# The identity that each chunk-group inverse begins with: two GpSimd copies or two SyncE DMAs

## The chip, the cores and the metric

The kernel runs on all 8 cores of one Trainium2 chip, one prompt sequence and 16 samples a core, with no traffic between the cores. Time is device time of the slowest core: the median of 3 runs before the change is 1431.43 us (1431.42 to 1432.8).

## The reference, cut to what matters

One mixer layer: a normalised input is projected, goes through two branches, and the two are gated, merged and projected. Branch A is a short gated convolution; branch B is a gated delta rule over 2048 tokens, eight heads of 128.

```
a_mat = where(strict, einsum('bhncd,bhnsd->bhncs', kb, k) * decay, 0.0)
a_mat = a_mat + eye(C)
sol = triangular_solve(a_mat, rhs, lower=True, unit_diagonal=True)
u, w = sol[..., :dv], sol[..., dv:]
def step(S, xs):
    v_new = u_c - w_c S
    o = qd_c S + aqk_c v_new
    S = S * gl_c + kd_c^T v_new
```

The kernel computes this in chunks of 128 tokens (16 a head), and forms the inverse of the unit triangular matrix itself.

## The kernel before, in words

The program has four blocks with a barrier of all engines between them. The first three make the modulation, the normalised transposed input (`hT`) and the decay factors. The fourth, called the head block here (from L1015 on), does both branches for the prompt and the samples. The last (from L1787) does gates, merge and output.

In the head block each engine runs its own in-order list. The five lists come from one table, `ORDER`, made by `head_order()`: it describes every step with its engine, cost and the steps it follows, and `Plan.run` takes at each turn the step with the lowest score (earliest start, plus a weight for a ScalarE table load, minus a weight for the chain behind it). A changed cost, engine or predecessor of one step can move every later step on every engine.

The work of branch B is cut into *preps*, *scans* and *outs*. A prep (32 of them, numbered G) handles a group of 4 chunks of a head: transposes, decay, products, and then the inverse by doubling, levels 0 to 6. Two sets of buffers (`ZP`, by parity) hold its inner matrices and three sets (`ZR`) what the scans read. The inverse is held twice, as `ZP["D"]` and, transposed, `ZR["DT"]`. Both start as four identities side by side (`identb2`, 128x512 in bf16, 1 KB a partition). At level 0 VectorE overwrites half of D's columns under a mask (step D0, L1707), which waits for the identity; the later levels follow (L1711, L1715). The identity (step `init`, L1260 for D and L1261 for DT) may be written when the prep two before has done its last product with D and DT (step w, L1421) and the scans three groups before have done their last output (L1447).

A scan (128, one a chunk) is L1432/L1434, L1612, L1439, L1723, L1730, then L1446/L1447 for the output. The outs (32) end with a product on GpSimd (L1271) and a store by SyncE (L1048). Branch A ends with a product on GpSimd (L1231) and a store by SyncE (L1045). For the samples each head's state is loaded by SyncE (L1028), used and stored (L1041); VectorE adds to it in L1660, GpSimd scales it in L1150. L1469 is the ScalarE step on a head's sample projection that GpSimd's sample convolution (L1123 to L1133) waits for; after the eighth of these, GpSimd starts the weight loads for the last block (L1073 `w_gate`, L1142 `w_out_a`, later L1082 `w_out_b`). L63 is the table load that ScalarE does between functions of the sets "silu" and "exp". L1653 is one of three multiply-adds of a convolution on VectorE, L1114 the first tap on GpSimd. L1297 and L1359 are the projections on TensorE, L1860 the gate and merge products of the last block. L1478 and L1603 are ScalarE reads of PSUM that need no table.

Of the kernel before, what the change touches and what calls it, by code (L numbers as in the profile page):

```python
# [11 lines left out]
ALU = mybir.AluOpType  # L12
# [5 lines left out]
D = 1024  # L18
# [4 lines left out]
GC = 4  # L23
# [58 lines left out]
class Plan:  # L82
# [114 lines left out]
}  # L197
PORT = {"pool": ("t0", "init", "qg", "xo", "m", "sc", "cf", "km", "C", "eg", "so2", "xb", "pr"), "dve": ("t1", "t2", "t3", "Sb", "D0")}


def head_order():
# [150 lines left out]
    def preps(parity):  # L352
        for G in range(parity, NH * NG, 2):
            u = G // 2

            def k(n):
                return ("prep", G, n)
            old = [("scan", (G - 3) * GC + GC - 1, "o")] if G >= 3 else []
            last = [("prep", G - 2, "nw")] if G >= 2 else []
            yield st("pool", k("init"), 1.45, *last, *old)  # L360
# [14 lines left out]
            for l in range(7):  # L375
# [3 lines left out]
                if l == 0:  # L379
                    yield st("pe", k("dd0"), 0.14, k("P0"))  # L380
                    yield st("dve", k("D0"), 0.57, k("P0"), k("init"))
# [42 lines left out]
def build_nc():  # L424
# [30 lines left out]
    with st:  # L455
# [6 lines left out]
        def sem(name):  # L462
            return st.enter_context(nc.semaphore(name))

        def count(name, steps):
            return Count(nc, st, name, steps)
# [471 lines left out]
        g_p = [count(f"g_p{s}", "iD iT qg") for s in range(2)]  # L938
# [76 lines left out]
        with nc.Block() as block:  # L1015
            @block.sync
            def _(sp):
                sp.dma_start(out=tail_q_s_d[:, :, 0:2, :], in_=cbufq_d4[:, :, 1:3, :]).then_inc(s_tq, 16)
                sp.dma_start(out=tail_a_s_d[:, :, 0:1, :], in_=cbufa_d4[:, :, 1:2, :]).then_inc(s_tq, 16)
                for eng, kind, i, name, *more in ORDER:  # L1020
# [3 lines left out]
                    if kind == "S":  # L1024
# [14 lines left out]
                        else:  # L1039
                            sp.wait_ge(d_d.sem, d_d.at(i, "sa3"))  # L1040
                            sp.dma_start(out=S_s_d[:, i].rearrange("s d e -> d s e"), in_=Ss).then_inc(s_so, 16)  # L1041
                    elif kind == "A":
# [17 lines left out]
            def _(g_):  # L1060
# [29 lines left out]
                for eng, kind, i, name, *more in ORDER:  # L1090
# [162 lines left out]
                    elif kind == "prep":  # L1253
                        s, n, r = i % 2, i // 2, i % 3
                        if name == "init":
                            if n:
                                g_.wait_ge(p_p[s].sem, p_p[s].at(n - 1, "w"))
                            if i >= 3:
                                g_.wait_ge(p_s.sem, p_s.at((i - 3) * GC + GC - 1, "o"))
                            g_p[s].up(g_.tensor_copy(out=ZP[s]["D"], in_=identb2[:, :]), n, "iD")  # L1260
                            g_p[s].up(g_.tensor_copy(out=ZR[r]["DT"], in_=identb2[:, :]), n, "iT")  # L1261
                        else:
                            u, g0 = i // 2, i % 2 * GW
                            g_.wait_ge(a_p_[s].sem, a_p_[s].at(n, "eg"))
                            g_.wait_ge(a_c[0].sem, a_c[0].at(u, "silu"))
                            g_p[s].up(g_.tensor_tensor(out=ZR[r]["qg"], in0=ring[u % 3]["q"][:, g0:g0 + GW], in1=ZP[s]["EG"], op=ALU.mult), n, "qg")
# [364 lines left out]
            def _(dve):  # L1631
                for eng, kind, i, name, *more in ORDER:
# [48 lines left out]
                    elif kind == "prep":  # L1681
# [22 lines left out]
                        elif name == "D0":  # L1704
                            dve.wait_ge(A.sem, A.at(n, "P0"))
                            dve.wait_ge(g_p[s].sem, g_p[s].at(n, "iT"))
# [326 lines left out]
```

## Time and profile before

The profiled execution took 1436.2 us, with a span of 1434.6 us on its slowest core, core 6; the runs without profile have a median of 1431.43 us.

| stage of core 6 (us from the span's start) | length | what it is |
|---|---|---|
| 0 to 256.5 | 256.5 | first three blocks, and the wait for the first `w_bra` |
| 256.5 to 1128.3 | 871.8 | head block |
| 1128.3 to 1434.6 | 306.3 | gates, merge, output |

| engine | busy us | share of the span |
|---|---|---|
| PE | 1143.7 | 80% |
| DVE | 790.8 | 55% |
| ACT | 748.4 | 52% |
| POOL | 443.1 | 31% |

The page's chain that ended last reaches back only to 1128.3 us, the barrier. Inside the head block one reads the stages (busy time of each engine in a stretch), the waits of each engine, and the order of time at the places of interest. Shares of busy time say what an added microsecond may meet there, not what it costs.

### The profile page before, as it was taken

The page shows a single profiled execution, that of the slowest core. Times are in us where ns is not written, and L with a number is a line of the kernel's source. Part 1 is how long each engine was busy: PE and PEld are TensorE (multiplying, and loading weights), DVE is VectorE, ACT ScalarE, POOL GpSimd, SP SyncE. Part 2 cuts the span into 40 slices and gives each one's busy share as a digit, 9 for nine tenths or more (in the row PEclk, how much of TensorE's full clock was granted, in tenths as well). Part 3 has the DMA queues.
Part 4 walks back from the last instruction along what each step waited for, and adds up shares of the span by engine and source line. Part 5 has one row for each costly group of instructions (what it writes and reads, how often), then busy time and mean ns, then how long its engine had stood idle before and what let it go on. Part 6 is the DMA issues. An engine that isn't in the chain of part 4 may idle for free. (4 is left out here: it accounts for less than half of the span.)

```text
span 1434.6 us, 29284 instructions; the slowest of 8 cores (1413.5 to 1434.6 us)
## 1 busy us (share of the span) xinstructions
PE 1143.7 (80%) x9032; PEld 627.2 (44%) x9032; DVE 790.8 (55%) x1483; ACT 748.4 (52%) x1622; POOL 443.1 (31%) x722
## 2 busy tenths in 40 slices
PE   1412242699999999999898989999986599999997
PEld 1112221245555555555555555655644245444442
DVE  0133334167887888976777767767763012333334
ACT  1034431157887788876675757676673112333332
POOL 1000001124445344453544543462543111111110
PEclk9955555899999999999899989998886699999999
DMA  7632211620403102112050323213069812131113
GB/s 149 109 90 74 74 19 24 114 38 9 71 11 57 31 19 49 32 40 71 19 117 13 82 47 79 70 32 81 15 134 172 230 34 76 59 118 59 59 59 147
DMA packets 59941, 99.82 MB, mean 70 GB/s; under 512 B 13816, under 2 KB 39960, under 8 KB 56208
## 3 DMA queue, kind: packets, MB, share of 16 engines
q0 software_dynamic: 10352, 33.97, 14.9%
q1 hardware_dynamic: 49440, 63.98, 14.3%
q8 instruction: 79, 1.29, 0.4%
q14 instruction: 70, 0.57, 0.1%
HBM read 105.24 MB, written 27.11 MB: 92 GB/s over the span
## 5 line engine op out<-in xcount | busy, mean ns | idle before, releaser
L1359 PE MATMUL ps_B<-sb_hT,sb_arena 128*128 128x512 bf16 x1024 | 270.7, 391 | 28.3 <-DMA sb_arena<-w_bra 16.3
L1297 PE MATMUL ps_B<-sb_hT,sb_wt 128*128 128x512 bf16 x1024 | 269.6, 388 | 3.5 <-ACT sb_arena L1478 1.6
L1653 DVE SCALAR_TENSOR_TENSOR sb_arena<-sb_arena,sb_vecs 128x1024 f32<-128x1024 f32 x144 | 195.9, 1363 | 11.0 <-POOL sb_arena L1114 9.2
L63 ACT ACT_TABLE_LOAD x113 | 145.0, 1283 | 52.8 <-PE ps_B L1860 21.0
L1860 PE MATMUL ps_B<-sb_hT,sb_arena 128*128 128x512 bf16 (+1 forms) x640 | 127.9, 343 | 21.0 <-PEq L1015 18.9
L1359 PEld LDWEIGHTS ps_B<-sb_hT,sb_arena 128*128 128x128 bf16 x1024 | 90.3, 99 | 122.4 <-issue 49.8
L1915 DVE TENSOR_TENSOR sb_arena<-ps_B,sb_arena 128x512 f32<-128x512 f32 (+1 forms) x66 | 44.8, 678 | 151.0 <-PE ps_B L1860 151.0
L1297 PEld LDWEIGHTS ps_B<-sb_hT,sb_wt 128*128 128x128 bf16 x1024 | 89.4, 99 | 85.3 <-issue 14.6
L1603 ACT ACTIVATE sb_arena<-ps_B 128x256 bf16<-128x256 f32 x224 | 87.7, 397 | 49.3 <-PE ps_B L1406 48.1
L1892 ACT ACTIVATE sb_arena<-ps_B 128x512 bf16<-128x512 f32 (+1 forms) x66 | 38.8, 587 | 129.3 <-PE ps_B L1860 129.2
L726 PE MATMUL ps_B<-sb_ident,sb_arena 128*128 128x128 f32 x128 | 31.0, 424 | 93.4 <-DVE sb_arena L701 93.4
L1711 DVE CAST_PREDICATED sb_arena<-sb_mkb,ps_B 128x256 bf16<-128x256 uint16 x160 | 69.1, 432 | 55.7 <-PE ps_B L1416 55.0
L1860 PEld LDWEIGHTS ps_B<-sb_hT,sb_arena 128*128 128x128 bf16 x640 | 53.8, 98 | 84.6 <-issue 25.7
L1829 POOL TENSOR_TENSOR sb_hT<-sb_arena 128x512 bf16<-128x512 f32 x24 | 30.5, 1270 | 180.9 <-DVE sb_arena L1915 180.9
L1715 DVE CAST_PREDICATED sb_arena<-sb_mkb,ps_B 128x256 bf16<-128x256 uint16 x192 | 82.6, 431 | 2.1 <-PE ps_B L1416 1.8
L1114 POOL TENSOR_SCALAR sb_arena<-sb_arena,sb_vecs 128x1024 f32<-128x1024 f32 x48 | 57.0, 1188 | 75.4 <-ACT sb_arena L1478 69.6
L1478 ACT ACTIVATE sb_arena<-ps_B 128x512 f32<-128x512 f32 x96 | 57.7, 602 | 39.6 <-PE ps_B L1297 38.7
L1723 DVE SCALAR_TENSOR_TENSOR sb_arena<-sb_arena,sb_egl,ps_B 128x128 f32<-128x128 f32 x120 | 41.4, 345 | 62.0 <-PE ps_B L1439 60.5
L726 PEld LDWEIGHTS ps_B<-sb_ident,sb_arena 128*128 128x128 f32 x128 | 25.1, 223 | 99.5 <-issue 99.5
L1860 PE MATMUL ps_B<-sb_arena,sb_wt 128*128 128x512 bf16 x256 | 62.4, 386 | 0.0
L1406 PE MATMUL ps_B<-sb_arena 128*128 128x64 bf16 x768 | 55.5, 196 | 7.7 <-DVE sb_arena L1715 7.2
L1860 PE MATMUL ps_B<-sb_arena 128*128 128x512 bf16 x256 | 61.0, 380 | 0.0
(268 smaller groups left out, 2301.8 us busy)
## 6 DMA issues: line engine op xcount, KB each, us to landing
sb_arena<-xp SPq DMA_DIRECT2D x32, 512.0 KB, 3.9
sb_wt<-w_head POOLq DMA_DIRECT2D x8, 1024.0 KB, 8.9
sb_arena<-w_bra POOLq DMA_DIRECT2D x32, 256.0 KB, 4.6
S_s<-sb_arena SPq DMA_DIRECT2D x8, 1024.0 KB, 6.4
y_p<-sb_arena SPq DMA_DIRECT2D x16, 512.0 KB, 2.9
sb_wt<-ada_w POOLq DMA_DIRECT2D x6, 1024.0 KB, 12.4
za_scratch<-sb_arena SPq DMA_DIRECT2D x32, 128.0 KB, 2.3
xbs_scratch<-sb_arena SPq DMA_DIRECT2D x32, 128.0 KB, 1.9
```

The costliest lines, as they stand in the source:

```text
L63: self.act.preload_act_table_set(self.SETS[name])
L726: ins = pe.transpose(out=B[2 + half][:, kk * 128:(kk + 1) * 128], in_=xh[i % 2][:, k * 128:(k + 1) * 128], identity=ident[:])
L1114: g_c[j].up(g_.tensor_scalar(out=accs[n % 2], in0=pres[j][:, 0:HW], scalar1=vecs[:, V_CB + ch:V_CB + ch + 1], scalar2=0.0, op0=ALU.mult, o ...
L1297: ins = pe.matmul(out=B[0][:, :], lhsT=wt[:, k, j * 128:(j + 1) * 128], rhs=hT[:, k, t0:t0 + 512], start=(k == 0), stop=(k == 7))
L1359: ins = pe.matmul(out=B[1][:, :], lhsT=wA[:, j, k, :], rhs=hT[:, k, t0:t0 + 512], start=(k == 0), stop=(k == 7))
L1406: ins = pe.matmul(out=half(X[:, sh], l), lhsT=z["U"][:, sl], rhs=rhs, start=True, stop=True)
L1478: a_e.up(act.activation(out=pres[j][:, 3 + nb * 512:515 + nb * 512], in_=B[0][:, :], func=AF.Copy), u, f"e{j}{nb}")
L1603: A.up(act.activation(out=even(z["P"], l), in_=half(X[:, 0:256], l), func=AF.Copy, scale=-1.0), n, name)
L1653: d_c[j].up(dve.scalar_tensor_tensor(out=acc, in0=pres[j][:, t:t + HW], scalar=vecs[:, V_CB + t * 24 + ch:V_CB + t * 24 + ch + 1], in1=acc ...
L1711: V.up(dve.copy_predicated(out=even4(z["D"], l), mask=mask4(mkDu, l), data=half4(Y[:, 0:256], l)), n, name)
L1715: V.up(dve.copy_predicated(out=odd4(R["DT"], l), mask=mask4(mkTu, l), data=half4(Y[:, 256:512], l)), n, name)
L1860: ins = pe.matmul(out=out, lhsT=lhs[:, k, :], rhs=rhs[:, k, :], start=(k == 0), stop=(k == 7))
```

## The change

The two copies of `init` go from GpSimd to two DMAs of SyncE, which read `identb2` and write D and DT. SyncE waits for the two conditions that GpSimd waited for. A semaphore for each parity (`s_eye`) counts 16 for each DMA, and D0 waits for 32 a prep in place of the GpSimd counter. In the description, `init` becomes a step of SyncE with a DMA step behind it, and it no longer holds the port that the planner keeps for GpSimd and some VectorE steps.

```diff
-    "pool": {"t0": (1.07, 1.12), "init": (1.11, 1.23), "qg": (1.034, 1.084), "xo": (1.215, 1.264), "m": (1.031, 1.083)},
+    "pool": {"t0": (1.07, 1.12), "qg": (1.034, 1.084), "xo": (1.215, 1.264), "m": (1.031, 1.083)},
...
-            yield st("pool", k("init"), 1.45, *last, *old)
+            yield st("sp", k("init"), 0.1, *last, *old)
+            yield st("dma", k("ident"), 2.5, k("init"))
...
-                    yield st("dve", k("D0"), 0.57, k("P0"), k("init"))
+                    yield st("dve", k("D0"), 0.57, k("P0"), k("ident"))
...
+                    elif kind == "prep":
+                        s, n = i % 2, i // 2
+                        if n:
+                            sp.wait_ge(p_p[s].sem, p_p[s].at(n - 1, "w"))
+                        if i >= 3:
+                            sp.wait_ge(p_s.sem, p_s.at((i - 3) * GC + GC - 1, "o"))
+                        sp.dma_start(out=ZP[s]["D"], in_=identb2[:, :]).then_inc(s_eye[s], 16)
+                        sp.dma_start(out=ZR[i % 3]["DT"], in_=identb2[:, :]).then_inc(s_eye[s], 16)
...
-                            g_p[s].up(g_.tensor_copy(out=ZP[s]["D"], in_=identb2[:, :]), n, "iD")
-                            g_p[s].up(g_.tensor_copy(out=ZR[r]["DT"], in_=identb2[:, :]), n, "iT")
...
-                            dve.wait_ge(g_p[s].sem, g_p[s].at(n, "iT"))
+                            dve.wait_ge(s_eye[s], 32 * (n + 1))
```

All five lists of the head block come out in another order. In the changed kernel the lines behind the diff have other numbers: L1469 becomes L1470, L1123 L1132, L1073 L1082, L1045 L1054, L1048 L1057, L1266 L1267, L1271 L1272, L1483 L1484, L1558 L1559, L1603 L1604; the new DMAs are L1049 and L1050. (L1483 is the silu of the output gate, L1558 and L1562 are two small steps with "exp" functions for the key norms.)

First place: GpSimd, from the last two preps' identities to the weight loads. Before:

```order
L1215 COPY sb_arena<-sb_arena 128x2
L1260 COPY sb_arena<-sb_identb 128x512
L1261 COPY sb_arena<-sb_identb 128x512
L1266 TENSOR_TENSOR sb_arena<-sb_arena 128x512
L1271 TENSOR_TENSOR sb_arena<-sb_arena 128x512
L1266 TENSOR_TENSOR sb_arena<-sb_arena 128x512
L1260 COPY sb_arena<-sb_identb 128x512
L1261 COPY sb_arena<-sb_identb 128x512
L1123 TENSOR_TENSOR sb_arena<-sb_arena,sb_vecs 128x48
```

And GpSimd of the changed kernel at the same place:

```order
L1224 COPY sb_arena<-sb_arena 128x2
L1272 TENSOR_TENSOR sb_arena<-sb_arena 128x512
L1267 TENSOR_TENSOR sb_arena<-sb_arena 128x512
L1132 TENSOR_TENSOR sb_arena<-sb_arena,sb_vecs 128x48
L1136 TENSOR_TENSOR sb_arena<-sb_cbufq,sb_vecs 128x48
```

The copies are gone, and one product of a prep (L1266) stands behind the weight loads now.

Second place: SyncE, around the second sample state. Before:

```order
L1051 DMA S_p<-sb_arena 128x128 [waits d_s]
L1041 DMA S_s<-sb_arena 128x16x128 [waits d_d]
L1045 DMA za_scratch<-sb_arena 128x512 [waits g_a]
L1028 DMA sb_arena<-sd 128x16x128 [waits S_s_out]
L1048 DMA xbs_scratch<-sb_arena 128x512 [waits g_o]
L1045 DMA za_scratch<-sb_arena 128x512 [waits g_a]
L1048 DMA xbs_scratch<-sb_arena 128x512 [waits g_o]
```

And SyncE of the changed kernel:

```order
L1049 DMA sb_arena<-sb_identb 128x512 [waits p_p0,p_s]
L1050 DMA sb_arena<-sb_identb 128x512
L1060 DMA S_p<-sb_arena 128x128 [waits d_s]
L1042 DMA S_s<-sb_arena 128x16x128 [waits d_d]
L1054 DMA za_scratch<-sb_arena 128x512 [waits g_a]
L1029 DMA sb_arena<-sd 128x16x128 [waits S_s_out]
L1054 DMA za_scratch<-sb_arena 128x512 [waits g_a]
L1057 DMA xbs_scratch<-sb_arena 128x512 [waits g_o]
L1049 DMA sb_arena<-sb_identb 128x512 [waits p_p1,p_s]
L1050 DMA sb_arena<-sb_identb 128x512
L1057 DMA xbs_scratch<-sb_arena 128x512 [waits g_o]
```

An identity's DMAs stand between stores, and behind the transfers of the sample state.

Third place: ScalarE, just ahead of the seventh of the eight L1469. Before:

```order
L1558 ACTIVATE sb_arena<-ps_B,sb_epsc 128x8
L1596 ACTIVATE sb_arena<-ps_B,sb_arena 128x128 x4
L1628 ACTIVATE sb_arena<-sb_arena 128x512
L1612 ACTIVATE sb_arena<-ps_B 128x128
L1562 ACTIVATE sb_arena<-sb_arena 128x8
L1527 ACTIVATE sb_arena<-ps_B 128x512
L1603 ACTIVATE sb_arena<-ps_B 128x8x32
L63 ACT_TABLE_LOAD
L1483 ACTIVATE sb_arena<-ps_B 128x512
```

And ScalarE of the changed kernel:

```order
L63 ACT_TABLE_LOAD
L1484 ACTIVATE sb_arena<-ps_B 128x512
L1528 ACTIVATE sb_arena<-ps_B 128x512
L1604 ACTIVATE sb_arena<-ps_B 128x128x2
L63 ACT_TABLE_LOAD
L1559 ACTIVATE sb_arena<-ps_B,sb_epsc 128x8
L1563 ACTIVATE sb_arena<-sb_arena 128x8
L1604 ACTIVATE sb_arena<-ps_B 128x4x64
L1604 ACTIVATE sb_arena<-ps_B 128x64x4
L1613 ACTIVATE sb_arena<-ps_B 128x128
L1607 ACTIVATE sb_arena<-ps_B 64x4x64
L63 ACT_TABLE_LOAD
```

Here the small "exp" steps fall between the two halves of the silu, with a table load on either side. Over the whole program ScalarE's list has 113 rows of L63 before and 119 after; ahead of the eighth L1469 (L1470) it has 82 and 90, ahead of the seventh 68 and 76, ahead of the sixth 60 and 64.

## Rows read from the trace of the kernel before

**Rows 1.** Stages: us, PE, PEld, DVE, ACT, POOL busy (count), PEclk, DMA share, GB/s.

```profile
256.50:1057.80 801.30, 745.16 (x6783) 425.46 (x6784) 596.11 (x1066) 559.73 (x1239) 361.51 (x607) 0.95 0.23 51
1057.80:1128.30 70.50, 37.15 (x308) 22.61 (x306) 24.12 (x54) 24.45 (x56) 23.92 (x38) 0.66 0.94 177
1128.30:1434.60 306.30, 293.38 (x1552) 133.78 (x1552) 96.32 (x168) 98.68 (x177) 42.21 (x35) 0.97 0.27 86
```

**Rows 2.** Order of time at the block's end: start us, us, engine [idle before it].

```profile
1095.81 0.39 SPq L1041 DMA_DIRECT2D S_s<-sb_arena  x1
...
1101.91 13.60 SPq L1048 DMA_DIRECT2D xbs_scratch<-sb_arena  x1
...
1117.58 0.43 SPq L1048 DMA_DIRECT2D xbs_scratch<-sb_arena  x1
...
1128.49 3.57 PE L1860 MATMUL ps_B<-sb_hT,sb_arena 128*128 128x512 bf16 x8 [18.89 <-PEq L1015]
```

**Rows 3.** Order of time at the weight loads, ScalarE and GpSimd.

```profile
1052.80 0.18 ACT L1469 ACTIVATE sb_XBs<-ps_B 128x16 bf16<-128x16 f32 x1
1052.94 0.61 POOL L1260 COPY sb_arena<-sb_identb 128x512 bf16<-128x512 bf16 x1 [3.63 <-PE ps_B L1447]
...
1054.07 0.27 POOL L1123 TENSOR_TENSOR sb_arena<-sb_arena,sb_vecs 128x48 f32<-128x48 f32 x1
...
1057.80 0.83 POOL L1073 DMA_DIRECT2D sb_arena<-w_gate  x1 [0.56 <-POOL sb_tail_q_p L1133]
```

**Rows 4.** Waits of PE, 256.5 to 1057.8: us in total, times, longest.

```profile
PE ps_B L1432 <- DVE sb_arena L1730: 9.0, 9, 2.3
PE ps_B L1406 <- DVE sb_arena L1715: 6.4, 11, 1.0
```

**Rows 5.** Groups of POOL, 256.5 to 1057.8: busy us, mean ns | idle before.

```profile
L1260 POOL COPY sb_arena<-sb_identb 128x512 bf16<-128x512 bf16 x30 | 20.9, 697 | 56.5 <-PE ps_B L1447 56.5
L1261 POOL COPY sb_arena<-sb_identb 128x512 bf16<-128x512 bf16 x30 | 18.4, 612 | 0.0
```

**Rows 6.** Order of time, one prep with the least time to D0.

```profile
883.28 0.61 POOL L1260 COPY sb_arena<-sb_identb 128x512 bf16<-128x512 bf16 x1 [2.42 <-PE ps_B L1447]
...
892.82 0.44 DVE L1707 COPY_PREDICATED sb_arena<-sb_mkb,sb_arena 128x256 bf16<-128x256 uint16 x1
```

**Rows 7.** Line L1045: duration ns min/median/max of the issue; its landing.

```profile
L1045 SPq DMA_DIRECT2D za_scratch<-sb_arena x32: 319/320/3787, 280.1 to 1084.8; - x32
...
DMA to landing us min/median/max: 1.8/2.3/12.8
```

**Rows 8.** Line L1028, in the same form.

```profile
L1028 SPq DMA_DIRECT2D sb_arena<-sd x8: 697/700/2077, 266.1 to 1050.9; - x8
...
DMA to landing us min/median/max: 6.3/6.6/13.2
```

**Rows 9.** Order of time, a copy beside a VectorE cast.

```profile
613.15 0.61 POOL L1260 COPY sb_arena<-sb_identb 128x512 bf16<-128x512 bf16 x1 [2.33 <-PE ps_B L1447]
613.20 0.65 DVE L1730 CAST sb_arena<-sb_arena 128x128 bf16<-128x128 f32 x1
```

**Rows 10.** Lines L1730 and L1653: duration ns min/median/max.

```profile
L1730 DVE CAST sb_arena<-sb_arena x128: 210/224/3660, 363.1 to 1106.8; 128x128 bf16<-128x128 f32 x128
...
L1653 DVE SCALAR_TENSOR_TENSOR sb_arena<-sb_arena,sb_vecs x144: 1269/1278/2775, 287.4 to 1039.1; 128x1024 f32<-128x1024 f32 x144
```

**Rows 11.** Waits of DVE for POOL, 256.5 to 1057.8.

```profile
DVE sb_arena L1653 <- POOL sb_arena L1114: 9.2, 5, 5.8
...
DVE sb_arena L1679 <- POOL sb_arena L1223: 6.0, 4, 1.6
```

**Rows 12.** L63 between one L1469 and the next: us, ACT busy (count), PEclk.

```profile
607.40:710.53 103.13, 12.83 (x10) 0.93 0.19 46
710.53:820.80 110.27, 12.83 (x10) 0.94 0.28 69
820.80:929.88 109.08, 10.26 (x8) 0.92 0.24 57
929.88:1052.98 123.10, 17.96 (x14) 0.90 0.22 53
```

**Rows 13.** Order of time of ACT around one table load.

```profile
553.57 0.60 ACT L1478 ACTIVATE sb_arena<-ps_B 128x512 f32<-128x512 f32 x1 [0.30 <-PE ps_B L1297]
554.06 0.38 ACT L1603 ACTIVATE sb_arena<-ps_B 128x256 bf16<-128x256 f32 x1
554.46 1.28 ACT L63 ACT_TABLE_LOAD   x1
555.75 0.60 ACT L1589 ACTIVATE sb_arena<-ps_B 128x512 f32<-128x512 f32 x1
```

More of the change, by code:

```diff
@@ L195 @@
             "T": (0.33, 0.42), "sa": (0.62, 0.7)},
[1 row of a table removed]
[1 row of a table added]
 }
-PORT = {"pool": ("t0", "init", "qg", "xo", "m", "sc", "cf", "km", "C", "eg", "so2", "xb", "pr"), "dve": ("t1", "t2", "t3", "Sb", "D0")}
+PORT = {"pool": ("t0", "qg", "xo", "m", "sc", "cf", "km", "C", "eg", "so2", "xb", "pr"), "dve": ("t1", "t2", "t3", "Sb", "D0")}
 def head_order():
@@ L937, in build_nc @@
         d_p = [count(f"d_p{s}", "kg kd u at " + " ".join(f"D{l} T{l}" for l in range(6))) for s in range(2)]
-        g_p = [count(f"g_p{s}", "iD iT qg") for s in range(2)]
+        g_p = [count(f"g_p{s}", "qg") for s in range(2)]; s_eye = [sem(f"identity_in{s}") for s in range(2)]
         p_s = count("p_s", "vn upd o"); a_s = count("a_s", "y"); d_s = count("d_s", "S Sb")
@@ L1254, in _ @@
                         s, n, r = i % 2, i // 2, i % 3
[L1255 to L1259, printed above, removed]
-                            g_p[s].up(g_.tensor_copy(out=ZP[s]["D"], in_=identb2[:, :]), n, "iD")
-                            g_p[s].up(g_.tensor_copy(out=ZR[r]["DT"], in_=identb2[:, :]), n, "iT")
[L1262 to L1266, printed above, removed]
+                        u, g0 = i // 2, i % 2 * GW
+                        g_.wait_ge(a_p_[s].sem, a_p_[s].at(n, "eg"))
+                        g_.wait_ge(a_c[0].sem, a_c[0].at(u, "silu"))
+                        g_p[s].up(g_.tensor_tensor(out=ZR[r]["qg"], in0=ring[u % 3]["q"][:, g0:g0 + GW], in1=ZP[s]["EG"], op=ALU.mult), n, "qg")
                     else:
```

## The prediction, made before the changed kernel ran

> **What bounds the kernel now.** I read the stages first, then the waits, then the order of time where a stage ends. The chain that ended last is of no use ahead of the barrier at 1128.3 us; behind it lie 306.3 us with PE busy 293.4 us of them [rows 1], which this change doesn't touch. So the question is when the head block ends.
>
> Its end is not TensorE's. PE's first product of the next block came after 18.89 us idle, released by the barrier [rows 2]. What was late is DMA: from 1057.8 to 1128.3 the DMA engines are 94% busy, PE 37.15 of 70.5 us [rows 1]. The last state store of the samples goes out at 1095.81, the store behind it needs 13.60 us to be issued, and SyncE's last store goes out at 1117.58 [rows 2]. This drain begins when GpSimd starts `w_gate` at 1057.80 [rows 3]; its bytes are the same after the change. I therefore take the block's end as tied to that issue, some 70.5 us behind it, and whatever the scans gain or lose behind 1058 us has 18.9 us of cover.
>
> What sets 1057.80? GpSimd's sample convolution starts at 1054.07, directly behind the last two copies, and needs the eighth L1469, which started at 1052.80 and took 0.18 [rows 3]: it could have started at 1053.0. So the real measure is how fast the lists come through the 801.3 us from 256.5 to 1057.8. There PE is busy 93% (745.16 us), DVE 74% (596.11), ACT 70% (559.73), POOL 45% (361.51) [rows 1]. No single engine is the bound in every place: PE waits in small pieces, most for DVE, 9.0 us for the cast L1730 in 9 waits and 6.4 us for L1715 in 11 [rows 4].
>
> **The sum is made against the profiled execution**, 1436.2 us (span 1434.6); the runs' median, 1431.43, is 4.8 us less. I add the same difference to the median.
>
> **Removed: 64 copies on GpSimd.** In the stretch 30 + 30 of them take 20.9 + 18.4 = 39.3 us, and GpSimd stands 56.5 us idle before them, for PE [rows 5]. POOL is 45% busy, so that is mostly slack. Three parts of it can reach the path:
> - At the weight loads: 1054.07 - 1053.0 = 1.1 us, at full price. -1.1.
> - DVE waits for POOL in 9.2 + 6.0 = 15.2 us [rows 11]. The copies are 39.3 of 361.5 us of POOL, 11%: 1.7 us of DVE, times DVE's busy share 0.74, gives 1.2. -1.2. (Bounds: 0 and 15.2.)
> - A copy may lengthen a DVE instruction beside it. The cast at 613.20 took 0.65 beside a copy that began 0.05 earlier [rows 9], against 0.22 in the median [rows 10]: 0.43. In the trace I find four lengthenings of this kind, of which this is the largest, and together they come to some 1.4 us. 1.4 times 0.74: -1.0. The bounds are 0 and what it would be if every copy held DVE back while DVE runs L1653 (144 times 1.278 = 184 us of 801, 23%): 39.3 times 0.23 = 9.0.
>
> The third term is where the Trainium skill would say more. SBUF — State Buffer, section "Who interferes with whom", says that a VectorE instruction with two SBUF inputs and a GpSimd instruction that reads SBUF exclude each other for the whole instruction. By that rule the copies cost DVE up to the second bound; by the rows it is nearer to the first. I go by the rows and keep the rule as a rival below.
>
> **Added: 64 DMAs on SyncE.** A store of the same 128 KB shape takes 0.32 us to issue and lands 1.8 us later at best and 2.3 in the median [rows 7]. D0 is far away: of the preps from the third on, the one with the least room is free just before 883.28, when the copy starts, and D0 runs at 892.82 [rows 6], 9.5 us. Two issues and a landing are 0.3 + 2.3 = 2.6 us. Cost 0. The cover goes if the identity comes behind a 1 MB sample state: L1028 lands in 6.6 us in the median, 13.2 at worst [rows 8]. Median plus the two issues is still under 9.5. The L1045 landing of 12.8 belongs to the drain behind 1058 us, where the last identity is already issued (it is free at 1052.9, rows 3), with 18.9 us of cover behind it.
>
> **Queued behind the new waits.** SyncE now waits for TensorE in front of stores. L1045 and L1048 behind it are late by what the identity waits, on the times of the trace up to some 11 us; nobody waits for them soon, since each of their buffers is written again one convolution or two outs later, over 20 us. The state load L1028 is late by up to 4 us in the same way; it lands long before its products. 0. At the start the four identity DMAs come behind the small copies of the state rows, and the first `w_bra` is on the other queue: 0, at worst 1 us.
>
> **Moved: everything.** The lists of all engines are new. What can be counted in them is ScalarE's table loads: 82 before and 90 after up to the eighth L1469, the step that leads to the weight loads. That is 8 loads of 1.28 us [rows 12, 13] more on ACT in the stretch that counts, 10.3 us; the two that are saved behind it are under cover. Bounds: 0 if all fall into ACT's idle 30%; above, rows 12 give a price: the stretch with 14 loads took 123.1 us, the other three with 28 loads took 322.5, or 107.5 for 9.3, thus 15.6 us for 4.7 loads, 3.3 us a load and 27 us for 8. That stretch differs in other ways too (PEclk 0.90). I take the load's own time by ACT's busy share, nearer to rows 13, where the engine goes on at once: 10.3 times 0.70 = +7.2.
>
> A rule of the skill makes this worse. ScalarE: Activation LUTs, section "What ACT_TABLE_LOAD costs", gives each switch a drain of about 1.38 us beside the load, 2.66 together. Here the step behind the load starts at 555.75, which is 1.29 us after the load's start, and the one ahead ended by 554.44: no such drain in this trace. By the rule the same term would be 21.3 times 0.70 = 14.9, by the rows 7.2; I go by the rows.
>
> **Sum:** -1.1 - 1.2 - 1.0 + 7.2 = +3.9 us. 1436.2 + 3.9 = 1440.1 for a profiled execution, and 1431.4 + 3.9 = **1435.3 us** for the median of the runs. About 0.2% (2.9 us) is what a measurement of this kernel can tell from no change, so this is slower by a little more than that.
>
> **Rivals.**
> - *The shared access is worth more* (ends faster). Each copy holds DVE back for its length when L1653 runs, 9.0 us by 0.74 = 6.7, and both convolutions' waits for POOL (15.2 us) fall by half, 7.6 by 0.74 = 5.6. It decides when more than 7.2 - 1.1 = 6.1 us come back on DVE. Sum: -1.1 - 6.7 - 5.6 + 7.2 = -6.2, 1425.2 us. For it: PE's longest waits are for DVE [rows 4]. Against: four lengthenings of some 1.4 us in all. The rule on the shared access from SBUF — State Buffer would end here. Chance 0.15.
> - *The added loads are free*: they fall into ACT's 30%, and the rest stands: -3.3, 1428.1 us. For it: the list puts a load where it expects ScalarE to be idle. Against: [rows 12]. It lies across the bound of 2.9. Chance 0.24, half of it beyond the bound.
> - *The new order costs more than its loads*: 3.3 us a load for half of the eight and 1.28 for the others, 13.2 + 5.1 - 3.3 = +15, or with 1.28 each in full +7.0. Middle +11, 1442 us. For it: the stretch with 14 loads [rows 12]. Against: [rows 13]. The drain that ScalarE: Activation LUTs gives would end here too. Chance 0.15.
> - *The identity is late*: behind each of 7 state transfers D0 waits 13.2 + 0.7 - 9.5 = 4.4 us, 31 us on a chain of preps that is busy all the time; half of it shown in the end, +15 and the order's +3.9: 1450 us. Against: the median landing 6.6. Chance 0.04.
> - *The change doesn't do what it says*: the identity would still be written before D0 by construction, so there is no such case.
>
> **How the numbers follow.** Forecast 0.42, with an own range of 1431 to 1439: 0.18 of it within 0.2% and 0.24 slower. Faster: 0.15 + 0.12 = 0.27, less 0.01 of the first rival that ends within: 0.26. Within: 0.18 + 0.12 + 0.01 = 0.31. Slower: 0.24 + 0.15 + 0.04 = 0.43. The range that should hold 8 in 10 reaches from the first rival to the third: 1425 to 1443 us.
>
> **What would show it.** Right: ACT's L63 count is 119 and its busy time is up by some 7.7 us; the eighth L1470 starts 3 to 6 us later than 1052.80 measured from the first branch A product; the drain from `w_gate` to the barrier is about 70 us again; D0 (its line is one further) never waits for a DMA; POOL's busy time is down by about 42 us. Wrong: D0 idle before a DMA `sb_arena<-sb_identb` in the waits; the eighth L1470 earlier than before; a drain shorter or longer by more than 5 us, which would mean that the end is not tied to the issue of `w_gate`; or DVE's busy time down by much more than 1.4 us.

## The result: 0.6% slower, and the profile after

The changed kernel takes 1437.82 us in the median (1436.28 to 1445.81), the kernel before 1431.42 beside it. The ratio is 1.0061 with an interval of 1.0036 to 1.0087: slower by 5 to 12 us, 8.7 by the ratio. The forecast was 1435.3, 3.9 us slower: the sign came out, the size was under half.

The profiled execution took 1445.39 us, with a span of 1443.9 on core 7. The page's lines on the engines, the table loads and the new DMAs (count, KB each, us from issue to landing):

```profile
PE 1153.0 (80%) x9032; PEld 629.7 (44%) x9032; DVE 791.7 (55%) x1483; ACT 756.3 (52%) x1628; POOL 398.5 (28%) x658
...
L63 ACT ACT_TABLE_LOAD x119 | 152.7, 1283 | 56.3 <-PE ps_B L1861 20.7
...
sb_arena<-sb_identb SPq DMA_DIRECT2D x64, 128.0 KB, 2.1
```

POOL is down 44.6 us and ACT up 7.9. The stages of core 7, from the first branch A product: to the first L1470, to `w_gate`, to the barrier, and to the end:

```profile
252.03:361.63 109.60, 103.87 (x600) 45.30 (x601) 52.03 (x67) 49.12 (x87) 29.25 (x49) 0.81 0.24 50
361.63:1068.90 707.27, 656.08 (x6191) 383.48 (x6188) 544.48 (x997) 520.26 (x1160) 290.80 (x498) 0.95 0.25 60
1068.90:1139.35 70.45, 36.51 (x309) 22.78 (x307) 24.70 (x57) 22.75 (x56) 23.00 (x38) 0.64 0.99 192
1139.35:1443.90 304.55, 291.95 (x1552) 133.43 (x1552) 96.22 (x168) 98.64 (x177) 42.18 (x35) 0.97 0.28 87
```

The last two answer to [rows 1]: the drain was 70.50 and is 70.45, the part behind the barrier was 306.3 and is 304.55. So the loss lies ahead of `w_gate`, 816.87 us against 801.30. The first of these rows is a trap: its granted clock is 0.81. Core 6 shows the same, and the other six cores don't. Core 5 of the same execution, to the first L1470 and on to `w_gate`:

```profile
246.72:344.42 97.70, 89.14 (x601) 41.02 (x602) 52.90 (x67) 48.80 (x87) 29.02 (x49) 0.99 0.29 56
344.42:1049.27 704.85, 652.71 (x6189) 382.77 (x6186) 545.43 (x997) 519.28 (x1160) 291.85 (x498) 0.96 0.25 61
```

At a clock of 0.99 the same work took 97.70 us, not 109.60. I don't explain those 12 us by the change. On core 5 of the kernel before the two stretches are 98.00 and 700.00; its row for the second:

```profile
342.60:1042.60 700.00, 652.73 (x6192) 383.18 (x6189) 543.63 (x999) 510.98 (x1153) 333.36 (x557) 0.96 0.22 51
```

PE's busy time is the same to 0.02 us, and 4.85 us of waiting are new. The other rows of core 7:

```profile
1064.76 0.18 ACT L1470 ACTIVATE sb_XBs<-ps_B 128x16 bf16<-128x16 f32 x1
1065.20 0.27 POOL L1132 TENSOR_TENSOR sb_arena<-sb_arena,sb_vecs 128x48 f32<-128x48 f32 x1 [5.19 <-ACT sb_XBs L1470]
...
1068.90 0.83 POOL L1082 DMA_DIRECT2D sb_arena<-w_gate  x1 [0.56 <-POOL sb_tail_q_p L1142]
...
1139.35 3.15 PE L1861 MATMUL ps_B<-sb_hT,sb_arena 128*128 128x512 bf16 x7 [18.62 <-PEq L1016]
```

Against [rows 2, 3]: GpSimd now goes on 0.26 us behind the end of the eighth L1470 instead of 1.09 us, and PE's idle time at the barrier is 18.62 where it was 18.89.

For the comparisons below I read the starts of the eight L1470 (L1469 before) on every core, from the core's first branch A product, and take the mean of the eight cores. Call the stretches between them periods.

| kernel (order, identity, number of S buffers) | ratio to before [95%] | seventh | eighth period |
|---|---|---|---|
| before (old, copies, 1) | 1 | 671.1 | 122.4 |
| after (new, DMAs, 1) | 1.0061 [1.0036, 1.0087] | 676.7 | 126.6 |
| e1 (old, DMAs, 1) | 1.0045 [1.0030, 1.0060] | 676.4 | 122.7 |
| e2 (new, copies, 1) | 1.0063 [1.0045, 1.0081] | 671.1 | 131.6 |
| e5 (old, DMAs, 2) | 1.0008 [0.9995, 1.0021] | 672.1 | 122.3 |
| e8 (old, copies, 2) | 1.0015 [1.0000, 1.0029] | 674.0 | 122.4 |
| e6 (new, DMAs, 2) | 1.0041 [1.0023, 1.0058] | 671.8 | 127.5 |
| e9 (old, DMAs, 1, load held) | 1.0016 [1.0003, 1.0029] | 673.3 | 122.2 |
| e10 (new, DMAs, 1, load held) | 1.0017 [0.9993, 1.0041] | 669.2 | 126.8 |
| e12 (as e6, 8 loads fewer) | 1.0018 [0.9997, 1.0040] | 670.5 | 126.2 |
| e3 (as before, 13 loads more) | 1.0126 [1.0112, 1.0140] | 689.4 | 124.1 |
| e4 (other weights, DMAs, 1) | 0.9955 [0.9941, 0.9970] | 659.2 | 121.8 |
| e7 (other weights, DMAs, 2) | 0.9903 [0.9869, 0.9936] | 656.4 | 122.0 |
| e11 (other weights, copies, 1) | 1.0048 [1.0027, 1.0068] | 673.6 | 126.7 |

In all of them `w_gate` to the barrier takes 67 to 70 us in this mean, and the rest 305. The two cores with the low clock make the seventh of after about 4 us too high: the other six have 672.7 in the mean. The steps come from one profiled execution of each kernel, the ratios from 4 to 12 runs beside runs of the kernel before. Executions in a slower state, at a lower granted clock on one die, are left out of the ratios but not of the medians given below.

### The profile page after: what moved, and what is told of

It reads as the page before. It is cut to its first block and busy times, and to the rows that moved or that the text cites. A ratio compares the mean times of both kernels' runs of the same rounds, so it can differ in the third digit from the quotient of the medians.

```text
span 1443.9 us, 29290 instructions; the slowest of 8 cores (1420.6 to 1443.9 us)
## 1 busy us (share of the span) xinstructions
PE 1153.0 (80%) x9032; PEld 629.7 (44%) x9032; DVE 791.7 (55%) x1483; ACT 756.3 (52%) x1628; POOL 398.5 (28%) x658
## 5 line engine op out<-in xcount | busy, mean ns | idle before, releaser
L1360 PE MATMUL ps_B<-sb_hT,sb_arena 128*128 128x512 bf16 x1024 | 278.7, 401 | 25.6 <-DMA sb_arena<-w_bra 15.7
L1298 PE MATMUL ps_B<-sb_hT,sb_wt 128*128 128x512 bf16 x1024 | 278.3, 398 | 3.7 <-ACT sb_arena L1479 2.4
L1654 DVE SCALAR_TENSOR_TENSOR sb_arena<-sb_arena,sb_vecs 128x1024 f32<-128x1024 f32 x144 | 196.6, 1367 | 8.8 <-POOL sb_arena L1123 7.0
L63 ACT ACT_TABLE_LOAD x119 | 152.7, 1283 | 56.3 <-PE ps_B L1861 20.7
L1360 PEld LDWEIGHTS ps_B<-sb_hT,sb_arena 128*128 128x128 bf16 x1024 | 91.9, 101 | 122.3 <-issue 70.1
L1861 PE MATMUL ps_B<-sb_hT,sb_arena 128*128 128x512 bf16 (+1 forms) x640 | 127.5, 342 | 20.7 <-PEq L1016 18.6
L1604 ACT ACTIVATE sb_arena<-ps_B 128x256 bf16<-128x256 f32 x224 | 87.4, 396 | 54.8 <-PE ps_B L1407 53.6
L1893 ACT ACTIVATE sb_arena<-ps_B 128x512 bf16<-128x512 f32 (+1 forms) x66 | 38.8, 588 | 127.7 <-PE ps_B L1861 127.5
L1123 POOL TENSOR_SCALAR sb_arena<-sb_arena,sb_vecs 128x1024 f32<-128x1024 f32 x48 | 58.9, 1226 | 124.7 <-ACT sb_arena L1479 118.1
L1716 DVE CAST_PREDICATED sb_arena<-sb_mkb,ps_B 128x256 bf16<-128x256 uint16 x192 | 82.3, 429 | 2.1 <-PE ps_B L1417 2.1
```

Of the source, the lines that this page charges most:

```text
L63: self.act.preload_act_table_set(self.SETS[name])
L1123: g_c[j].up(g_.tensor_scalar(out=accs[n % 2], in0=pres[j][:, 0:HW], scalar1=vecs[:, V_CB + ch:V_CB + ch + 1], scalar2=0.0, op0=ALU.mult, o ...
L1298: ins = pe.matmul(out=B[0][:, :], lhsT=wt[:, k, j * 128:(j + 1) * 128], rhs=hT[:, k, t0:t0 + 512], start=(k == 0), stop=(k == 7))
L1360: ins = pe.matmul(out=B[1][:, :], lhsT=wA[:, j, k, :], rhs=hT[:, k, t0:t0 + 512], start=(k == 0), stop=(k == 7))
L1604: A.up(act.activation(out=even(z["P"], l), in_=half(X[:, 0:256], l), func=AF.Copy, scale=-1.0), n, name)
L1654: d_c[j].up(dve.scalar_tensor_tensor(out=acc, in0=pres[j][:, t:t + HW], scalar=vecs[:, V_CB + t * 24 + ch:V_CB + t * 24 + ch + 1], in1=acc ...
```

## Experiments 1 and 2: the order and the DMAs apart

The prediction gave the loss to the new order and nothing to the DMAs. e1 keeps the old lists and turns each `init` into two DMAs at the place where SyncE comes to it; e2 has the new lists with the copies on GpSimd.

```
e1, on before:
+        ORDER = [("sp", *o[1:]) if o[1] == "prep" and o[3] == "init" else o for o in ORDER]
+        (SyncE's two dma_start with s_eye, and D0's wait, as in the change)
e2, on after:
+        ORDER = [("pool", *o[1:]) if o[1] == "prep" and o[3] == "init" else o for o in ORDER]
+        (GpSimd's two tensor_copy, and D0's wait, as before the change)
```

Expected of e1:

> All engines keep the lists of the kernel before, except that the 64 identity copies leave GpSimd's list and stand as 64 DMAs at the same places of the overall order in SyncE's. Theory A (the loss is the new order alone): the time is that of before less what the copies held up, -1 to -4 us, about 1428.5 us. Theory B (the DMAs themselves cost: late identity, delayed stores, traffic beside the weight loads): +5 to +9 us as in the changed kernel, about 1438 us. If both share, in between.

Expected of e2:

> All engines have the lists of the changed kernel, but the identity is written by GpSimd's two copies, at the place where SyncE's DMAs stood. Theory A (order): +9 to +13 us over before, since the order costs +6 to +9 and the copies come on top in a list that has no room planned for them, about 1442 us. Theory B (DMAs): within 2 us of before, 1431 us.

Measured: 1435.99 us for e1 and 1438.61 for e2, with 1429.68 for before beside them. Each half alone costs about as much as both together, so there are two causes, and they don't add up. e1 lies in theory B's range of +5 to +9 us, e2 at the lower edge of theory A's. The DMAs were not free: +0.45% in an unchanged order, and the last two columns above say where: all of e1's loss is there at the seventh step, and the eighth period is that of before. The trace of e1 has one new wait. Core 2, in order of time, rows of SyncE, of GpSimd's load and of L1728 (the first S of a head's scans, L1727 before):

```profile
606.72 0.60 POOL L1073 DMA_DIRECT2D sb_wt<-w_head  x1 [0.28 <-issue]
...
608.77 0.34 SPq L1060 DMA_DIRECT2D S_p<-sb_arena  x1
...
609.26 0.47 SPq L1049 DMA_DIRECT2D sb_arena<-sb_identb  x1
...
609.78 0.63 SPq L1050 DMA_DIRECT2D sb_arena<-sb_identb  x1
...
615.32 0.29 DVE L1728 COPY sb_arena<-ps_B 128x128 f32<-128x128 f32 x1 [4.25 <-DMA S_p<-sb_arena]
```

`S` has one buffer. At the end of a head SyncE stores it (L1060, 64 KB), and the next head's first S may overwrite it only when the store has landed. This one landed at 615.22, 6.45 us after its issue; VectorE, whose list goes on in order, stood idle for 4.25 us. The same place in the kernel before:

```profile
602.87 0.61 POOL L1260 COPY sb_arena<-sb_identb 128x512 bf16<-128x512 bf16 x1 [2.33 <-PE ps_B L1447]
602.88 0.34 SPq L1051 DMA_DIRECT2D S_p<-sb_arena  x1
...
603.42 0.61 POOL L1261 COPY sb_arena<-sb_identb 128x512 bf16<-128x512 bf16 x1
603.97 0.59 POOL L1064 DMA_DIRECT2D sb_wt<-w_head  x1
...
606.13 0.29 DVE L1727 COPY sb_arena<-ps_B 128x128 f32<-128x128 f32 x1 [0.65 <-PE ps_B L1439]
```

The load of 1 MB of head weights stood behind the two copies in GpSimd's list, and the copies behind their own wait for PE. So the load went out 1.09 us after the store, which landed in 1.5 us. Without the copies it goes out 2.05 us ahead of the store. In e1 every core has such a wait for the store at the end of the third head and nowhere else: landings of 6.4 to 9.8 us, and idle times before L1728 of 4.2 to 7.5 us, 4.9 in the mean. Before, that place has 0.7 to 0.9 us. The difference, 4 us, and the loss by the ratio, 0.45% or 6.4 us (4.3 to 8.6), are of one size.

The changed kernel has it too, at the end of its first head. Core 5:

```profile
432.54 0.61 POOL L1073 DMA_DIRECT2D sb_wt<-w_head  x1
...
435.19 0.34 SPq L1060 DMA_DIRECT2D S_p<-sb_arena  x1
...
441.33 0.29 DVE L1728 COPY sb_arena<-ps_B 128x128 f32<-128x128 f32 x1 [2.89 <-DMA S_p<-sb_arena]
```

2.6 to 4.9 us on the eight cores, 3.2 in the mean, against 0.5 before.

## Experiments 3 and 4: the price of the loads, and another order

e3 forgets the loaded table at 13 places ahead of the eighth step, so that the set that is in place is loaded once more: the same functions run with 95 loads instead of 82. e4 is the changed kernel with the planner's two weights changed; it has 90 loads there, as after has.

```
e3, on before:
+                            if nb == 1 and u % 2 and tables.now == "silu":
+                                tables.now = None
...
+                                if cc == 0 and i % 4 == 1:
+                                    tables.now = None
e4, on after:
-    plan = Plan(0.6, 0.03)
+    plan = Plan(0.55, 0.02)
```

> The kernel before with 13 more table loads on ScalarE, all ahead of the eighth L1469 (95 in place of 82), each a reload of the set that is in place: 8 ahead of the decay exponentials of a prep, 5 ahead of the second half of a gate's silu. Order and work are otherwise the same. Theory of the prediction (a load costs its 1.28 us by ScalarE's busy share 0.70): +11.7 us, 1443 us. Rival (loads fall into idle time): 0 to +3 us. Rival (a load costs its full time or more, 3.3 us at the most): +17 to +43 us.

> The changed kernel with the planner's two weights at 0.55 and 0.02 in place of 0.6 and 0.03: another order of all lists with the same number of table loads in all (119) and the same DMAs. Theory of the prediction (the number of loads makes the difference): as the changed kernel, +5 to +9 us over before, 1438 us. Rival (an order costs by its whole arrangement, of which the loads are a small part): it may lie anywhere from -15 to +15 us; a time more than 4 us away from the changed kernel's speaks for it.

Measured: e3 1447.98 us, ratio 1.0126, which is 18 us (16 to 20) for 13 loads or 1.39 us a load (1.23 to 1.54): the full 1.283 us of a load, where the prediction took 0.70 of it. e4: 1423.67 us, ratio 0.9955. With the same number of loads as the changed kernel it is faster than before. So a load can cost its full length, and yet the number of loads doesn't tell which of two orders is faster. ScalarE's loads take 152.7 us in all in both.

## Experiments 5 to 8: the late store, tested

The next four are e5, e9, e6 and e8. There are two ways to take the wait away. e5, e6 and e8 give S a second buffer, so that L1728 waits for the store of the head before the last (e8 is the control):

```
-        S = ar.f32(128)
+        S2 = [ar.f32(128)]; ... S2.append(ar.f32(128))
...
-                        sp.dma_start(out=S_p_d[h], in_=S).then_inc(s_S, 16)
+                        sp.dma_start(out=S_p_d[h], in_=S2[h % 2]).then_inc(s_S, 16)
...
-                                if h:
-                                    dve.wait_ge(s_S, 16 * h)
+                                if h >= 2:
+                                    dve.wait_ge(s_S, 16 * (h - 1))
```

e9 keeps one buffer and holds the load back until the store has landed, which tells the two suspects apart: the load ahead of the store, and the identity DMAs behind it.

```
e9, on e1:
                 def load(h):
...
+                    if h >= 3:
+                        g_.wait_ge(s_S, 16 * (h - 2))
```

> The old order with the identity by 64 DMAs (1.0045 of before), and the heads' state S in two buffers in turn, so that a head's first S waits for the S_p store of the head before the last. Theory S (the 6.5 us landing of one S_p store, for which VectorE waited 4.2 to 7.5 us on every core, is the whole loss): 1428 to 1433 us, 0.998 to 1.001 of before; no wait of the first S for a DMA is left. Theory T (the loss comes from the DMAs otherwise, by SyncE's list or by shared access to the memory, and the wait of S lies beside it): 1435 to 1438 us, 1.003 to 1.005, with the wait gone.

> The old order with the identity by 64 DMAs, and each head's 1 MB weight load of GpSimd, from the fourth on, issued only when the S_p store three heads before it has landed (only one of them, at the end of the third head, is held back by it, about 3 us). One S buffer, as before. Theory L (the S_p store is late because the 1 MB load, which two copies of GpSimd and their wait had kept behind it, now stands ahead of it): the store lands in 1.5 to 2.5 us again, the first S does not wait for it, and the time is 1428 to 1433 us, 0.998 to 1.001 of before. Theory Q (the store is late because of the two identity DMAs that SyncE issues right behind it): it still takes 5 us or more, and the time stays at 1435 to 1438 us, 1.003 to 1.006.

> The changed kernel with the heads' state S in two buffers. Theory S (the changed kernel too pays for one late S_p store, after its first head, 2.6 to 4.9 us, and some of the 1 to 2 us at the next ones; its order is otherwise as good as the old one): 1430 to 1434 us, 0.999 to 1.002 of before. Theory O (the new order costs 0.63% with copies, without any late store, so the wait is not what makes it slow): 1435 to 1438 us, 1.003 to 1.006 of before.

> The kernel before with the heads' state S in two buffers, as a control. Both theories: no store of S_p is late there (each lands in 1.5 to 3.6 us, ahead of the next S), so two buffers bring nothing: 1429 to 1433 us, 0.998 to 1.001 of before. If it is faster by 0.3% or more, the second buffer has a worth of its own, and the results of the other kernels with it are to be read against this one.

Measured, with 1429.86 us for before: e5 1430.29, e9 1432.07, e6 1435.32, e8 1433.14. In the old order the second buffer gives the whole loss back to within the interval, 1.0008 from 1.0045, and the held load about two thirds of it, 1.0016 (1.0003 to 1.0029). The control is no faster than before (1.0015), so the second buffer has no worth of its own. Up to some 0.2%, which these runs don't resolve, the wait for the store is the cost of the 64 DMAs there. In e9 the same place on core 2 reads:

```profile
608.33 0.34 SPq L1060 DMA_DIRECT2D S_p<-sb_arena  x1
...
608.82 0.47 SPq L1049 DMA_DIRECT2D sb_arena<-sb_identb  x1
...
609.34 0.59 SPq L1050 DMA_DIRECT2D sb_arena<-sb_identb  x1
...
610.40 0.60 POOL L1075 DMA_DIRECT2D sb_wt<-w_head  x1 [4.28 <-DMA S_p<-sb_arena]
611.58 0.29 DVE L1730 COPY sb_arena<-ps_B 128x128 f32<-128x128 f32 x1 [0.95 <-PE ps_B L1442]
```

The identity DMAs still stand right behind the store, and it lands in 1.5 to 1.6 us on all eight cores. So the load is what made it late, not they. In e5, with the load ahead again, it takes 6.5 to 7.7 us on every core, and nobody waits for it. In its whole list on core 2 (ns of the issue, then us to landing) no wait is named:

```profile
L1060 SPq DMA_DIRECT2D S_p<-sb_arena x8: 338/338/396, 444.1 to 1116.3; - x8
...
DMA to landing us min/median/max: 1.5/2.8/10.3
```

How late is late? In e1 on core 2 the load landed at 615.04 and the store, issued 2.05 us behind it, at 615.22. The store counts as landed only with the load, although it is a sixteenth of its size. So it is wherever a store was issued behind a load still in flight: 64 cases (eight cores each of after, e1, e4, e5, e6, e7, e11 and e12), with the load 0.9 to 7.0 us ahead and the store taking 10.9 to 2.4 us, and each time it landed 0.2 to 0.7 us behind the load. DMA: Bandwidth & Descriptors of the Trainium skill, section "Queues, rings and completion order", says that each DMA engine takes turns between its queues packet by packet, which alone would let a small store through early; and that the write which raises the semaphore lands only after all earlier writes of that engine, of every queue. The second rule fits these times. That the semaphore's write is what waited, no run here shows.

e6 is the case that separates the two causes in the changed kernel. Without the late store it is still 0.41% slower than before, in theory O's range. Its gain on the changed kernel, 1.0041 against 1.0061, is smaller than the intervals. It has the same sum at the seventh step as before (671.8 against 671.1) and loses 5.1 us in the eighth period alone: something else costs there.

## Experiments 9 to 12: what the new order costs

```
e12, on e6:
+                            lone = (u, j) in ((5, 1), (10, 1), (12, 1), (14, 0))
+                            if not lone:
                                 tables.need("silu")
-                            a_c[j].up(act.activation(out=R["qkv"[j]], ..., func=AF.Silu), u, "silu")
+                            a_c[j].up(act.activation(out=R["qkv"[j]], ..., func=AF.Copy if lone else AF.Silu), u, "silu")
```

e12 leaves out four of the silu operations of branch B's convolution, which are copied, so its output is not the reference's. It is read for its time alone. e7 is e4 with the second buffer, e10 the changed kernel with the held load, e11 the kernel before with `Plan(0.55, 0.02)`.

> The changed kernel with the planner's other two weights (0.9955 of before, although VectorE waited 4.9 to 7.8 us for the S_p store at the end of its second head), now with the heads' state S in two buffers. Theory S (a wait of the first S for the store is paid in full): that run's 1423.7 less 5 to 6 us, 1417 to 1420 us, 0.991 to 0.993 of before. Theory H (part of the wait is hidden, as other work fills it): 1420 to 1423 us, 0.993 to 0.996.

> The changed kernel with GpSimd's 1 MB load of a head's weights, from the fourth on, issued only once the S_p store three heads before has landed; one S buffer. Theory L (in the changed kernel too the one late store, after its first head, is late behind such a load, which was issued 2.5 us ahead of it): that store lands in 1.5 to 2.5 us, the first S there waits under 1 us for it, and the time is that with two S buffers or a little less gain: 1434 to 1437 us, 1.003 to 1.006 of before. Theory Q (the store is late by the identity DMAs behind it): it takes 5 us or more again and the time is the changed kernel's, 1437 to 1439 us.

> The kernel before, its copies on GpSimd as they are, with the planner's other two weights alone. Theory P (the 1% that those weights brought the changed kernel is the order's, whoever writes the identity): 1420 to 1426 us, 0.993 to 0.998 of before. Theory D (that order is good because the copies are gone from GpSimd's list): 1429 to 1438 us, 1.000 to 1.006.

> The changed kernel with two S buffers (1.0041 of before, no late store), and four of its Silu operations over 128x1024, each alone between operations of the other table, computed as a plain copy, which needs no table: the output of those four is not that of the reference, and 8 table loads fewer stand ahead of the eighth sample step, 82 as in the kernel before, in an order that is otherwise the changed one. Theory N (the number of loads is what the new order costs): 8 x 1.38 us less than 1435.3 at full price, 1424 to 1427 us, 0.996 to 0.998 of before; at the 0.70 share of the prediction 7 us less, 1428 to 1430 us. Theory O (the new order costs by where the work stands and not by its loads, which are hidden there): 1433 to 1436 us, 1.002 to 1.005 of before.

Measured, with 1429.69 us for before:

- e7, 1416.82 us: the second buffer is worth 0.52% here, 7.4 us with an uncertainty of some 5, where L1728 waited 4.9 to 7.8 us for the store. Theory S, a little beyond its range. This is the fastest of all, 0.97% under the kernel before (0.9869 to 0.9936).
- e10, 1433.24 us: the one added wait of GpSimd takes the changed kernel from 1.0061 to 1.0017. The store that took 5.7 to 8.1 us lands in 1.6 to 2.8, and no first S waits for it. Theory L again, with more gain than it forecast (1.003 to 1.006). By the steps the gain lies ahead of the seventh (669.2, 1.9 us less than before), and the loss in the eighth period stays (126.8). Whether holding the load is better than a second buffer in this order (1.0017 against 1.0041) the intervals don't settle.
- e11, 1436.8 us: the same two weights that make the changed kernel faster make the kernel before slower. Theory D, as far as the forecast goes; but the lists differ everywhere, so it says only that the gain of e4 is not a property of the weights alone. The edit itself, copies to DMAs, is +0.6% with one pair of weights and about -0.9% with the other (0.9955 against 1.0048).
- e12, 1432.62 us: 8 loads fewer bring 0.23%, 3.3 us, or 0.4 us a load, with an uncertainty of about 4 us for the eight. Both sizes of theory N were lower (1424 to 1427 and 1428 to 1430). It came out a little under theory O's range. By the steps, two of the eight fell in the third period, which didn't shrink; 0.6 us of the gain are there at the sixth step, 1.3 at the seventh and 2.6 at the eighth.

So the loads that the new order added are at most a part of its loss. The place of the rest is the eighth period, which has 14 loads before and after: 122.2 to 122.7 us in the five kernels with the old lists and 82 loads, 126.2 to 127.5 in the four with the new ones and the DMAs. In the mean of the eight cores TensorE is as busy in both (114.1 to 114.6 us and 113.6 to 115.0); its idle time in the period is 8.1 to 8.3 us in the first and 12.3 to 12.7 in the second. Core 5 of e5 and, below it, of e6:

```profile
918.68:1039.59 120.91, 113.01 (x1070) 68.84 (x1068) 88.96 (x169) 88.17 (x199) 54.37 (x87) 0.93 0.23 61
```

```profile
922.80:1050.93 128.13, 115.80 (x1051) 69.82 (x1052) 93.66 (x164) 87.66 (x199) 49.81 (x86) 0.91 0.21 55
```

Of these 7.2 us, 4.4 are idle time of TensorE; the other 2.8 are busy time at a granted clock of 0.91 instead of 0.93 and are not in the mean of the cores. VectorE is busy 4.7 us more with five instructions fewer: something it runs there has become longer. The changed kernel's own trace, core 5:

```profile
1005.68 3.60 POOL L1159 TENSOR_TENSOR sb_arena<-sb_arena,sb_eg_bc 128x2048 f32<-128x2048 f32 x1
...
1005.98 4.38 DVE L1654 SCALAR_TENSOR_TENSOR sb_arena<-sb_arena,sb_vecs 128x1024 f32<-128x1024 f32 x1
1010.29 0.43 DVE L1708 COPY_PREDICATED sb_arena<-sb_mkb,sb_arena 128x256 bf16<-128x256 uint16 x1
1010.62 0.43 DVE L1716 CAST_PREDICATED sb_arena<-sb_mkb,ps_B 128x256 bf16<-128x256 uint16 x1
...
1011.20 0.37 PE L1407 MATMUL ps_B<-sb_arena 128*128 128x64 bf16 x4 [2.95 <-DVE sb_arena L1716]
```

L1654 takes 1.28 us in the median. Here it began 0.30 us behind GpSimd's 3.60 us product on the samples' state and ended 1.08 us behind that product's end: it did its work only when GpSimd was done. Two steps of an inverse stood behind it, and PE waited 2.95 us for them. This wait is there on all eight cores of after, e2, e6, e10 and e12, 2.94 to 3.04 us, and on none of the other kernels with this planner's weights, whose longest waits there are 1.2 us. TensorE's waits for L1716 up to `w_gate` rose with it; on core 7 they are 10.3 us, against 6.4 for the same pair in [rows 4]:

```profile
PE ps_B L1407 <- DVE sb_arena L1716: 10.3, 18, 2.9
```

With one more wait, of 1.3 us for ScalarE early in the period, and less the 1.2 us that the old lists have there, that makes 3 of the 4 to 5 us by which the period grew. The other orders fit in part: e4 and e7 have no such meeting in the period and 122 us, e11 has one (TensorE waits 3.38 us, on all cores) and 126.7, but only 1.8 us more idle time of TensorE than before. All this is read from the traces; no run moved the two instructions apart, so the meeting as the cause of the new order's loss is argued and not shown.

It is no property of the new order alone. The old one has such meetings at other places, as here before the change on core 5, where the cast that takes 0.22 us took 3.65:

```profile
748.79 3.60 POOL L1150 TENSOR_TENSOR sb_arena<-sb_arena,sb_eg_bc 128x2048 f32<-128x2048 f32 x1
748.82 3.65 DVE L1730 CAST sb_arena<-sb_arena 128x128 bf16<-128x128 f32 x1
...
752.73 0.22 PE L1432 MATMUL ps_B<-sb_arena 128*128 128x128 bf16 x1 [2.29 <-DVE sb_arena L1730]
```

Up to `w_gate` VectorE's lengthenings of over 1 us, each against the median of its line, add up to 16.5 us before and 14.9 after (mean of the cores), so the new order has no more of them; they stand elsewhere. Where the eight such products (8 x 3.60 us) meet VectorE's steps is decided by the order, and in the three meetings named here TensorE waited 2.3 to 3.4 us.

In the new order the DMAs in place of copies also bring something: e2's eighth period is 131.6 us against 127.5 for e6, and 1.0063 against 1.0041 over all, 3 us, though within the intervals. On every core of e2 TensorE waits once 3.2 us for ScalarE in that period, where e6 has the 1.3. In the old order it is 1.0015 against 1.0008, 1 us and within the intervals.

## Why the prediction was right in its sign, and where its steps failed

- *The block's end is tied to the issue of `w_gate`.* It held in every kernel: the drain on the profiled cores 70.50 and 70.45 us, and the part behind the barrier did not grow (306.3 and 304.55).
- *Removed copies, -1.1 - 1.2 - 1.0.* At the weight loads 0.83 of the 1.09 us came back. VectorE's waits for POOL [rows 11], in the same stretch of core 7, are 7.0 + 4.5 = 11.5 us, where the prediction had 15.2 less 1.7. The lengthened instructions can't be read apart, since the busy time of DVE rose by 0.9 us. Together the three terms were 3.3 us; e6 against e2 gives 3 us and e5 against e8 gives 1, both with an uncertainty about as large.

```profile
DVE sb_arena L1654 <- POOL sb_arena L1123: 7.0, 3, 5.8
DVE sb_arena L1680 <- POOL sb_arena L1232: 4.5, 3, 1.5
```

- *The added DMAs cost nothing.* This is the step that failed. D0 never waits for a DMA, as forecast, on any core; its only idle time is behind ScalarE, here on core 7:

```profile
L1708 DVE COPY_PREDICATED sb_arena<-sb_mkb,sb_arena x32: 433/452/1534, 334.8 to 1078.1; 128x256 bf16<-128x256 uint16 x32
its engine sat idle before it (us, times) until:
  ACT sb_arena L1604: 7.6, 8
```

  But I asked only who waits for the new DMAs, and whether the stores behind them have waiters. I listed L1045 and L1048 and left out L1051, the one store for which an engine on the chain waits. And I priced the removed copies as slack and not as what they held back: the 1 MB load that GpSimd issues behind them. Price: +5.3 us in the old order (e1 against e5); in the changed kernel 3.2 us of idle time, and 2.9 (e6) or 6.3 us (e10) by the cures, each with an uncertainty of 4 to 5.
- *A small error beside it:* I took 0.32 us for an issue of an identity, from the store [rows 7]. They took 0.47 and 0.59 us in the median. Nothing came of it.

- *Eight loads more, +7.2.* The count came out (119 in all), ACT's busy time too (+7.9 for 7.7). The price is right for neither case that I measured: 1.39 us a load in e3, 0.4 (with an uncertainty of 0.5) in e12, for 0.90 taken. As the measure of the new order it was the wrong one, since e4 is faster with as many.
- *The eighth L1470, 3 to 6 us later.* Core 5: 798.4 us from the first branch A product against 793.0, +5.4. The six cores without the low clock are 6.4 us later in the mean, between -0.2 and +10: the upper edge of the forecast.

The sum, +3.9 us, has the right sign and lies below the 5 to 12 us measured. That it came so near is in good part luck: at e12's price the eight loads are worth about 3 us and not 7.2, which with the 3.3 us taken off for the copies would have left no change, and two things that the sum had left out stood in for the rest, a late store of about 3 us and a meeting of two instructions of about 3 us (the second argued only).

The prediction weighed the rule on the shared access from the Trainium skill (SBUF — State Buffer, section "Who interferes with whom") against rows in which copies of 0.61 us lengthened VectorE by 0.4 us, and went by the rows. The 4.38 us of L1654 beside L1159 agree with it to 0.2 us: it ended 1.08 us behind GpSimd's product, where it takes 1.28 alone. So does the copy of [rows 9], beside which the cast ended 0.09 us behind the copy's end. What made the rule look weak was that the copies are short and seldom meet VectorE. [Rows 10] already had a cast of 3660 ns; I should have looked for its neighbour, the longest GpSimd instruction, and asked where the new order puts that one.

## What to carry to other kernels

- Before an instruction is taken from an in-order engine, look at what stands behind it and what it waits for: with its wait gone, the engine's next transfer starts earlier. List every small transfer that is in flight then and has a waiter on the chain. A second buffer for what is stored (64 KB here) or one wait ahead of the large load takes that chance away; where there was nothing to cure, the buffer cost at most 0.3% (e8).
- Where a planner makes the order, a change of one step is a draw among orders: the same edit gave 1.0061 and, with two other weights, 0.9955 (against 1.0048 for those weights without it). Judge the edit with the order held fixed, and the order by itself, and read where GpSimd's longest instruction meets VectorE's.

## What the runs showed of the hardware

- A 64 KB store of SyncE lands in 1.5 to 1.6 us where little else is in flight, and in 5.7 to 10.9 us when a 1 MB load of GpSimd was issued 0.9 to 2.7 us ahead of it (2.4 to 3.7 us when it was issued 7.0 ahead). It landed 0.2 to 0.7 us after the load in all 64 cases. With the load behind the store it took 1.5 to 1.6 us on the eight cores of e9.
- A VectorE cast of 0.22 us took 3.65 us, and a multiply-add of 1.28 us took 4.38 us, beside a GpSimd product of 3.60 us, whose own time stayed 3.60.
- A table load took 1.283 us in every kernel, and 13 more of them, each a reload of the set in place, cost 1.39 us each in the whole time. Eight fewer, at other places, brought 0.4 us each.
